# Two-layer decoder step: a convolution's norm two tiles ahead, a mixer's split output projection, expert weights into freed ring slots, and row sums by TensorE

## The chip, the cores and the metric

The kernel runs on one core of one Trainium2 chip, as one program. The metric is device time in microseconds (us). PE is TensorE, DVE VectorE, ACT ScalarE, POOL GpSimd, SP SyncE; SP issues nearly all transfers, on one hardware queue. A name ending in q (SPq) in the profile is an engine's sequencer.

## What is computed

A prompt of 512 tokens (four tiles of 128, t = 0 to 3) and 8 samples of one token (tile TT = 4) pass through two layers of width 1024, in fp32. Layer 0 mixes tokens by sliding-window attention and a matrix memory (mLSTM), layer 1 by a Conformer convolution; after each stands a hierarchical mixture of 32 experts, of which each token uses two.

```python
# layer 0, mixer
z = h @ w_in                                   # q, k, v of the window; q, k, v, gates of the memory; og
att = window_attention(...)                    # 8 heads, window 128
(c1, n1, m1), hs = lax.scan(mlstm_chunk, ...)  # memory, chunk by chunk
hs = hs * lax.rsqrt(jnp.mean(hs * hs, -1) + EPS) * g_mnorm
out_b = sigmoid(og) * hs
y = jnp.concatenate([att, out_b], -1) @ w_out  # the output projection
...
# layer 1, convolution module
a, gate = jnp.split(h @ w_pw1 + b_pw1, 2, -1)
u = a * sigmoid(gate)
y = causal_dwconv(ext, w_dw) + b_dw            # 31 taps
y = silu(layernorm(y, ln_g, ln_b))
out = y @ w_pw2 + b_pw2
...
# after each: residual, rmsnorm, router (top group, top 2 experts in it), experts, residual; then a last rmsnorm
```

The outputs are also the new window keys and values, the memory's state (p_mlstm_*, s_mlstm_*) and the convolution's last rows.

## The kernel before

The program has a function or a block for each engine and stage; their order on an engine is the order in which they are written, and semaphores tie the engines together. `wait_ge(E["x"], n)` waits for the n-th increment of x.

**Mixer** (`mixer_pe`, `mixer_act`, `mixer_dve`, `mixer_pool`). Sixteen attention steps run in a software pipeline of TURNS = 17 rounds (`score`, `turn`, `attend`), with the input projection's groups (GROUPS) and the samples' attention put between. Then the memory's four chunks c = 0 to 3 follow: `spread(c)` broadcasts gate rows over partitions (L759) and forms the state scores (L762); DVE's `weigh` makes decays, `collect(c)` the numerators (L772) and the state's update (L779), DVE's `gather` the normed output, `turn_out(c)` transposes it (L785), and `out_project(t, hf)` (L798) multiplies tile t, both attention rows (k = 0 to 3) and memory rows (k = 4 to 7), by one half of the output weight WO: eight k, which in fp32 are 16 instructions on PE. Pieces of the samples' memory (`sample_keys`, `outer(b)`, `sample_reads`, `sample_project`, L806) are set between. POOL multiplies the sigmoid gates by the norm's gain, tile by tile (L517), and PE's `sample_keys` waits for that.

**The norm before an expert layer** is class `Ffn`: `square`, `mean`, `root`, `scale`, `turn`, `copies`, `route`, and `store(sp, t)` (L297), which writes the normed rows of a tile to HBM; the experts' tokens are gathered from there. Its order of tiles is given as a list.

**Expert layers** (`moe_*`, class `Pass`). Routing on DVE gives each expert's list; POOL gathers its rows (L1752), PE multiplies by gate, up (L1618) and down (L1639), POOL scatters the weighted rows to HBM (L1749). An expert has three matrices of 2 MB; the ring holds three experts, so nine matrices. PREFETCHED says how many of the first nine are loaded before the layer begins; SP loads the remaining ones once all normed rows are stored, then one more each time a product frees a slot (`sp_rest`; all by L1543). At a layer's end `last_out` scatters, SP loads the rows of both picks for each tile (L1854), DVE sums them into X (`combine`, L1508), and ACT and DVE norm the sum (`norm1`, or the last norm).

**Convolution** (`conv_part`). The first weight comes in two halves: `load_w1(sp, 0, ...)` near the end of layer 0's experts, `load_w1(sp, 1, ...)` after the rows. PE transposes the vectors (L1917), then `glu(c)` (L2183) makes eight column blocks; taps run on PE, DVE and POOL. Then the layer norm: `means` (L2251 prompt, L2254 samples), `centre` (L2468), ACT's square (L2360), `variance` (L2263), a root, `scale` (L2480), the swish (L2367) and `project` (L2282, samples L2275), tile by tile in ORDER = [0, TT, 1, 2, 3], the variance one tile ahead.

**The end** is the same sum as after layer 0, with the last norm and stores.

## Time and profile before

| | us |
|---|---|
| median of three runs | 1717.96 |
| lowest, highest | 1712.19, 1721.13 |
| profiled execution | 1714.08 |
| its span | 1712.3 |

The profiled span falls into: the mixer and its projection up to about 358, routing to 382, expert stream 0 to 864, the head of the convolution (rows, sums, turns) to 899, gated product and taps to 1066, norm and second product to 1184, routing to 1208, expert stream 1 to 1680, the last sums to 1712. Over the span PE is busy 80%, DVE 27%, ACT 20%, POOL 18%; 477.8 MB are moved.

How to read it: a timeline row has the start, the length, engine, source line, operation, written <- read tiles, and in brackets how long the engine stood idle before it and what released it. A row of an issuing queue (SPq) is the issue, not the transfer.

### The profile page before, as it was taken

Reading aid. Unit: us, or ns where it says so; the run is one execution under the profiler, and the core shown is the slowest. Engines: PE = TensorE matmul, PEld = TensorE weight load, DVE = VectorE, ACT = ScalarE, POOL = GpSimd, SP = SyncE. Lnnn points to the kernel's source line nnn. Section 1 sums busy time; section 2 is a strip of 40 time slices with the busy share of each in tenths; the row PEclk is TensorE's granted clock in tenths of the full one; section 3 lists DMA queues with packets and bytes.
Section 4 is the critical chain, followed back from the end, with each engine's and each line's share of the span. In section 5 each row is a group of like instructions: output and inputs, shape, how many; then the busy total and the mean of one; then the engine's idle time right before and its main releaser. Section 6 shows DMA issues by size and latency. Waiting matters only on the chain. (4 is left out here: it accounts for less than half of the span.)

```text
span 1712.3 us, 20946 instructions
## 1 busy us (share of the span) xinstructions
PE 1372.7 (80%) x7966; PEld 755.2 (44%) x7966; DVE 458.3 (27%) x994; ACT 343.0 (20%) x732; POOL 305.2 (18%) x403
## 2 busy tenths in 40 slices
PE   5999989939977777777739998686799877777771
PEld 3544555625544444444424444453455444444440
DVE  1066444241100100100034987224111000100004
ACT  3144323121100000000022544442111000000002
POOL 1110010111211111111106757000121111111110
PEclk9999868869999999999969999788899999999996
DMA  7810110489999999999983005003999999999994
GB/s 206 259 51 1 19 31 13 53 342 418 419 420 420 420 421 420 420 421 420 403 303 141 0 0 203 15 13 156 379 419 419 421 421 421 419 420 419 421 409 187
DMA packets 99154, 477.80 MB, mean 279 GB/s; under 512 B 25586, under 2 KB 28690, under 8 KB 49912
## 3 DMA queue, kind: packets, MB, share of 16 engines
q1 hardware_dynamic: 86040, 452.41, 65.5%
q0 software_dynamic: 13056, 24.62, 5.3%
q8 instruction: 35, 0.57, 0.1%
q14 instruction: 23, 0.19, 0.0%
HBM read 467.24 MB, written 28.27 MB: 289 GB/s over the span
## 5 line engine op out<-in xcount | busy, mean ns | idle before, releaser
L1618 PE MATMUL psum<-ring,arena 128*64 128x256 f32 x4096 | 472.0, 385 | 94.2 <-DMA ring<-in_w_expert_up 56.2
L1618 PEld LDWEIGHTS psum<-ring,arena 128*64 128x64 f32 x4096 | 293.9, 138 | 254.7 <-DMA ring<-in_w_expert_up 78.0
L1639 PE MATMUL psum<-ring,arena 128*64 128x512 f32 x1024 | 242.3, 615 | 77.4 <-issue 75.7
L1742 POOL COPY arena<-arena 128x1 int32 (+1 forms) x122 | 23.2, 190 | 841.3 <-DVE arena L1720 645.5
L1639 PEld LDWEIGHTS psum<-ring,arena 128*64 128x64 f32 x1024 | 80.5, 140 | 194.6 <-issue 190.9
L1720 DVE COPY arena<-psum 128x512 f32<-128x512 f32 x64 | 44.3, 691 | 329.7 <-PE psum L1639 329.7
L2183 PE MATMUL psum<-arena,ring 128*128 128x512 f32 x256 | 113.2, 601 | 1.5 <-PEq L121 1.5
L1711 DVE TENSOR_TENSOR arena<-psum,arena 128x256 f32<-128x256 f32 x64 | 27.2, 424 | 304.3 <-ACT arena L1683 304.3
L2426 DVE SCALAR_TENSOR_TENSOR psum<-arena,psum 128x512 f32<-128x512 f32 x136 | 102.8, 756 | 14.4 <-PE psum L2197 9.8
L1677 ACT ACTIVATE arena<-psum 128x512 f32<-128x512 f32 x64 | 38.2, 597 | 322.1 <-PE psum L1605 322.1
L2144 POOL TENSOR_TENSOR ring<-ring 128x512 f32<-128x512 f32 x72 | 91.6, 1273 | 37.9 <-ACT ring L2324 24.3
L1714 DVE TENSOR_TENSOR arena<-arena,psum 128x256 f32<-128x256 f32 x64 | 26.9, 421 | 237.1 <-PE psum L1618 237.1
L1687 ACT ACTIVATE arena<-psum 128x256 f32<-128x256 f32 x64 | 24.6, 384 | 309.9 <-PE psum L1627 309.9
L2183 PEld LDWEIGHTS psum<-arena,ring 128*128 128x128 f32 x256 | 49.3, 193 | 63.1 <-issue 63.1
L1752 POOL DMA_INDIRECT arena<-h_rows,arena x64 | 66.9, 1045 | 54.7 <-POOL arena L1742 54.7
L1683 ACT ACTIVATE arena<-psum 128x256 f32<-128x256 f32 x64 | 24.6, 384 | 251.4 <-PE psum L1618 251.4
L1749 POOL DMA_INDIRECT y_rows<-arena x58 | 59.4, 1025 | 51.2 <-POOL arena L1742 51.2
L798 PE MATMUL psum<-ring 128*128 128x512 f32 x128 | 64.1, 659 | 0.7 <-ACT ring L889 0.7
L1605 PE MATMUL psum<-keep,arena 128*128 128x128 f32 x256 | 48.6, 313 | 19.1 <-DMA arena<-h_rows,arena 19.1
L2324 ACT ACTIVATE ring<-arena 128x512 f32<-128x512 f32 x80 | 55.3, 717 | 34.3 <-POOL ring L2144 33.5
L2282 PE MATMUL psum<-ring 128*128 128x512 f32 x128 | 59.8, 628 | 0.0
L593 PE MATMUL psum<-ring,arena 128*128 128x512 f32 x128 | 56.7, 593 | 0.0
(408 smaller groups left out, 1242.9 us busy)
## 6 DMA issues: line engine op xcount, KB each, us to landing
ring<-in_w_expert_gate SPq DMA_DIRECT2D x64, 2048.0 KB, 34.3
ring<-in_w_expert_up SPq DMA_DIRECT2D x64, 2048.0 KB, 34.5
ring<-in_w_expert_down SPq DMA_DIRECT2D x64, 2048.0 KB, 34.5
ring<-in_w_pw SPq DMA_DIRECT2D x4, 2048.0 KB, 25.1
ring<-y_rows SPq DMA_DIRECT2D x16, 512.0 KB, 6.9
ring<-in_w_in_mix SPq DMA_DIRECT2D x3, 2048.0 KB, 42.3
ring<-in_w_out_mix SPq DMA_DIRECT2D x1, 4096.0 KB, 18.7
ring<-in_w_pw SPq DMA_DIRECT2D x1, 4096.0 KB, 12.8
```

Source lines behind the costliest of these rows:

```text
L593: last = nc.tensor.matmul(P_, HT[:, k, t * 128:(t + 1) * 128], WN[:, k, 136 + w * 512:648 + w * 512], start=first, stop=end)
L798: last = nc.tensor.matmul(P[:, 4 + hf, :], mix(k)[:, t * 128:(t + 1) * 128], WO[:, k, hf * 512:(hf + 1) * 512], start=(k == 0), stop=(k == ...
L1605: last = nc.tensor.transpose(P[:, 0, c * 128:(c + 1) * 128], xk[:, c, :], ident)
L1618: last = nc.tensor.matmul(P[q * CAP:(q + 1) * CAP, bank, 0:HF], Q["xt"][:, c, h, :], w[:, h, c, q * HF:(q + 1) * HF], start=(h == 0 and c ...
L1639: last = nc.tensor.matmul(P[q * CAP:(q + 1) * CAP, 4, :], Q["hidt"][:, c, h, :], ring(u)[2][:, h, c, q * HB:(q + 1) * HB], start=(h == 0 a ...
L1749: pool.indirect_dma_start(out=y_half, out_offset=off, in_=Q["yb"][:, u, :], in_offset=None, bounds_check=2 * YROWS - 1, oob_is_err=False). ...
L1752: pool.indirect_dma_start(out=Q["xg"][:, u, :], out_offset=None, in_=h_half, in_offset=off, bounds_check=2 * TOK - 1, oob_is_err=False).th ...
L2144: G.tensor_tensor(acc, old, C["term"][:, m % 3, :], ALU.add).then_inc(F["term_used"], 2 if j == 1 else 1)
L2183: last = nc.tensor.matmul(P[:, 2 * (c % 2) + g, :], w, HT[:, k, 0:NP_], start=(k == 0), stop=(k == KT - 1))
L2282: last = nc.tensor.matmul(P[:, 4 + hf, :], C["y"][:, k, cols(t)], W2[:, k, hf * 512:(hf + 1) * 512], start=(k == 0), stop=(k == CT - 1))
L2324: nc.scalar.activation(C["term"][:, m % 3, :], C["ext"][:, c, at:at + NP_], ACT.Copy, scale=tap(c, at)).then_inc(F["term_made"], 1)
L2426: link(V.scalar_tensor_tensor(out=y, in0=C["ext"][:, c, j:j + NP_], scalar=tap(c, j), in1=y, op0=ALU.mult, op1=ALU.add))
```

## The change

It does this:
- Mixer: the gates' columns are turned at round 12, the keys' at 15, where chunk 0's broadcast goes too; chunk 0's state scores, decays and the first attention halves go into round 16. The output projection is divided: `attention_half(t, hf)` (k 0 to 3) and `state_half(t, hf)` (k 4 to 7) into the same PSUM bank. The sigmoid goes to round 12. The norm's gain is multiplied once into WO's rows 4 to 7 on POOL. The samples' last work is done before tile 3's, and the norm's order is [0, 1, 2, TT, 3].
- Weights: SP loads three of layer 0's matrices after the third state turn's queue of stores, three more after PE's last projection and before the stores of TT and 3, and one more when tiles 0 and 1 are stored (PREFETCHED 7). In layer 1 two are loaded before the last tile's store, three behind it (PREFETCHED 9).
- End of layer 0: state rows, vectors and the second half of the first convolution weight are loaded before the rows of the picks. `last_out` copies its slot before it waits for the product.
- Stage ends: tile 2 (and TT at the end) is summed by PE, as identity x X plus diagonal weights x rows, in PSUM; ACT copies it back and squares it.
- Convolution's norm: prompt's means before the samples', three centres ahead, variances two tiles ahead, arguments and swishes in halves, ORDER [0, 1, TT, 2, 3].

```diff
@@ mixer_pe
             for i in range(TURNS):
                 if i < len(STEPS):
                     score(i)
+                if i == TURNS - 1:
...
+                    state_scores(0)
...
+                    attention_half(0, 0)
                 if i:
                     turn(i - 1)
...
+                if i == 12:
+                    turn_cols()
                 if i == 15:
-                    turn_cols()
-                if i == 16:
                     turn_kout()
...
+                    broadcast(0)
+                if i == TURNS - 1:
+                    attention_half(0, 1)
                 if i:
                     attend(i - 1)
...
+            def state_half(t, hf):
+                if t == 0:
+                    pe.wait_ge(E["wo_scaled"], 1)
+                pe.wait_ge(E["outb_copied"], t + 1)
+                for k in range(4, KT):
+                    last = nc.tensor.matmul(P[:, 4 + hf, :], mix(k)[:, t * 128:(t + 1) * 128], WO[:, k, hf * 512:(hf + 1) * 512], start=False, stop=(k == KT - 1))
+                last.then_inc(E["wout"], 1)
...
             for c in range(1, TT):
-                spread(c)
...
+                broadcast(c)
+                state_scores(c)
+                state_half(c - 1, 0)
...
+                outer(2 * c - 1)
+                state_half(c - 1, 1)
...
+                numerators(c)
+                updates(c)
+                attention_half(c, 0)
+                outer(2 * c)
...
+                attention_half(c, 1)
...
                 turn_out(c)
-            out_project(TT - 1, 0)
             sample_reads()
             ffn_turn(TT - 2, 0, 1)
-            out_project(TT - 1, 1)
...
+            sample_project()
+            state_half(TT - 1, 0)
+            state_half(TT - 1, 1)
@@ mixer_pool
+            nc.gpsimd.tensor_tensor(WO[:, 4:8, :], WO[:, 4:8, :], GCOL.unsqueeze(2).to_broadcast((128, 4, D)), ALU.mult).then_inc(E["wo_scaled"], 1)
...
-            for t in range(NT):
-                q = slice(0, rows(t))
-                nc.gpsimd.tensor_tensor(M["sog"][q, t, :], M["sog"][q, t, :], M["gmr"][q, :], ALU.mult).then_inc(E["sog_scaled"], 1)
@@ SP, end of the mixer
-                for t in range(TT):
+                for t in (0, 1):
                     ffn0.store(sp, t)
+                sp.wait_ge(E["sm_c1"], NS_)
+                sp.wait_ge(E["outb_turned"], TT)
+                sp.wait_ge(out_pool, stores["pool"])
+                load_weights(sp, 0, 0, 0, weight_in, lambda i: None, (1, 2))
+                load_weights(sp, 0, 1, 1, weight_in, lambda i: None, (0,))
+                ffn0.store(sp, 2)
                 sp.wait_ge(E["wout"], 2 * TT + 1)
                 sp.wait_ge(E["sm_out"], 64)
-                sp.wait_ge(out_pool, stores["pool"])
-                load_weights(sp, 0, 0, 0, weight_in, lambda i: None, (0, 1))
+                load_weights(sp, 0, 0, 0, weight_in, lambda i: None, (0,))
+                load_weights(sp, 0, 1, 1, weight_in, lambda i: None, (1, 2))
                 ffn0.store(sp, TT)
-                load_weights(sp, 0, 0, 0, weight_in, lambda i: None, (2,))
+                ffn0.store(sp, 3)
+                ffn0.wait_stored(sp, (0, 1))
+                load_weights(sp, 0, 2, 2, weight_in, lambda i: None, (0,))
@@ moe_sp, layer 0, ahead of the rows
                     load_w1(sp, 0, w1a_in)
+                    sp.wait_ge(main_pass.s["y_done"], main_pass.at("y_done", NE - 2, 0))
...
+                        sp.dma_start(C["strows"][0:4 * ROW0, j, :], st_conv[4 * j:4 * j + 4].rearrange("b k c -> (b k) c")).then_inc(st_in, 16)
...
+                    sp.dma_start(V_[0:CK, :], A["w_dw"][0]).then_inc(vec_in, 16)
...
+                    sp.wait_ge(main_pass.s["y_done"], main_pass.at("y_done", NE - 1, 0))
+                    sp.wait_ge(main_pass.s["gate_done"], main_pass.at("gate_done", NE, 0))
+                    load_w1(sp, 1, w1b_in)
                 main_pass.await_scatters(sp, 0)
@@ moe_pe
+                def total(t):
+                    i, r, b = PE_SUMS.index(t), rows(t), bank_of(t)
...
+                    for n, (w, src) in enumerate(((ident, X[:, t, :]), (WDIAG[:, i, 0, :], comb(t, 0)), (WDIAG[:, i, 1, :], comb(t, 1)))):
...
+                        for hf in range(2):
+                            last = nc.tensor.matmul(P[0:r, b + hf, :], w[0:r, 0:r], src[0:r, hf * 512:(hf + 1) * 512], start=(n == 0), stop=(n == 2))
@@ conv_part, SP
-                    for t in ORDER:
+                    for t in ORDER[:-1]:
                         ffn1.store(sp, t)
+                    ffn1.wait_stored(sp, [TT])
+                    sp.wait_ge(F["pw_done"], pw_upto(NT))
+                    for m in (4, 5):
+                        load_weights(sp, 1, m // 3, m // 3, weight_in, lambda i: None, (m % 3,))
+                    ffn1.store(sp, ORDER[-1])
+                    for m in (6, 7, 8):
+                        load_weights(sp, 1, m // 3, m // 3, weight_in, lambda i: None, (m % 3,))
@@ conv_part, PE
                     means()
                     variance(0)
+                    variance(1)
                     for i in range(NT):
-                        if i + 1 < NT:
-                            variance(i + 1)
                         project(i)
+                        if i + 2 < NT:
+                            variance(i + 2)
@@ conv_part, DVE
-                    centre(0)
+                    for i in range(3):
+                        centre(i)
                     for i in range(NT):
-                        if i + 1 < NT:
-                            centre(i + 1)
                         scale(i)
+                        if i + 3 < NT:
+                            centre(i + 3)
```

## Rows read from the trace of the kernel before

**Rows 1.** Windows: stretch, length; busy (instructions) PE, PEld, DVE, ACT, POOL; clock, DMA share, GB/s

```profile
285.00:312.00 27.00, 26.84 (x123) 16.69 (x121) 11.95 (x39) 6.74 (x20) 3.44 (x6) 0.87 0.07 25
352.00:400.00 48.00, 22.69 (x182) 14.81 (x182) 16.89 (x68) 7.75 (x16) 4.98 (x8) 0.64 1.01 419
400.00:800.00 400.00, 326.34 (x2294) 180.75 (x2290) 41.06 (x80) 36.48 (x80) 65.56 (x108) 0.99 1.01 420
870.00:899.00 29.00, 8.69 (x40) 7.20 (x40) 15.66 (x17) 10.71 (x24) 0.00 (x0) 0.56 0.97 323
882.00:888.00 6.00, 3.34 (x15) 2.53 (x13) 5.86 (x8) 3.91 (x9) 0.00 (x0) 0.50 1.04 251
1068.00:1178.00 110.00, 91.73 (x385) 55.10 (x383) 27.82 (x42) 44.91 (x88) 0.00 (x0) 0.83 0.07 17
1213.00:1216.00 3.00, 3.00 (x28) 1.86 (x26) 0.42 (x1) 0.39 (x1) 0.00 (x0) 0.88 0.08 29
```

**Rows 2.** Chain that ended last, 1066 to 1208: start, length, what

```profile
1066.45 1.60 PE psum L2251 x2
...
1071.38 1.24 DVE ring L2468
1072.64 1.06 ACT ring L2360
1073.75 3.70 PE psum L2263 x16
...
1080.38 3.18 ACT ring L2367 x8
...
1087.34 15.66 PE psum L2282 x32
...
1159.93 13.93 PE psum L2282 x32
...
1182.10 2.62 DMA h_rows<-arena
...
1199.45 7.67 DMA arena<-h_rows,arena
```

**Rows 3.** Timeline of SP's queue, at the three hand-overs: start, length, what is issued

```profile
355.91 0.30 SPq L297 DMA_DIRECT2D h_rows<-ring  x1
...
362.99 0.37 SPq L1543 DMA_DIRECT2D ring<-in_w_expert_gate  x1
...
388.36 0.37 SPq L1543 DMA_DIRECT2D ring<-in_w_expert_gate  x1
...
870.43 5.23 SPq L1854 DMA_DIRECT2D ring<-y_rows  x10
...
1215.02 0.37 SPq L1543 DMA_DIRECT2D ring<-in_w_expert_gate  x1
```

**Rows 4.** Timeline of PE, mixer's chunks and head of the convolution

```profile
230.39 3.78 PE L759 MATMUL psum<-x,ring 4*128 4x128 f32 x16 [0.69 <-ACT ring L889]
...
311.21 0.63 PE L785 MATMUL psum<-keep,ring 128*128 128x128 f32 x4
312.53 8.83 PE L798 MATMUL psum<-ring 128*128 128x512 f32 x16 [0.69 <-ACT ring L889]
...
346.22 3.64 PE L806 MATMUL psum<-ring 128*8 128x256 f32 x64
...
896.59 1.06 PE L1917 MATMUL psum<-keep,ring 36*128 36x36 f32 x8 [3.67 <-DMA ring<-in_b_pw]
```

**Rows 5.** Timeline of POOL, before the memory's first chunk

```profile
214.92 5.28 POOL L517 TENSOR_TENSOR arena<-arena,ring 128x512 f32<-128x512 f32 x5
```

**Rows 6.** Timeline of DVE, start of routing 0 and of the row sums

```profile
358.42 0.22 DVE L1959 CAST arena<-keep 128x128 bf16<-128x128 f32 x1
...
874.07 2.62 DVE L1508 SCALAR_TENSOR_TENSOR x<-ring,arena,x 128x1024 f32<-128x1024 f32 x2 [10.65 <-DMA ring<-y_rows]
```

**Rows 7.** Source line of the expert gathers, landing times of all 64

```profile
DMA to landing us min/median/max: 4.8/6.8/8.2
```

More of the change, by code:

```diff
@@ L780, in collect, with attention_half @@
                 last.then_inc(E["upd_done"], 1)
+            def attention_half(t, hf):
+                if t:
+                    pe.wait_ge(E["wout_added"], nth_out(t - 1, hf))
+                if t == TT - 1:
+                    pe.wait_ge(E["att_copied"], len(STEPS))
+                for k in range(4):
+                    nc.tensor.matmul(P[:, 4 + hf, :], mix(k)[:, t * 128:(t + 1) * 128], WO[:, k, hf * 512:(hf + 1) * 512], start=(k == 0), stop=False)
+            def state_half(t, hf):
[5 more added lines that the diff above has]
+                last.then_inc(E["wout"], 1)
             def turn_out(c):
@@ L1818, in moe_part @@
             y_in = [[sem(f"y_in{t}_{k}") for k in range(2)] for t in range(TT)]
-            END = {n: sem("end_" + n) for n in "gain_in squares roots made".split()}
+            END = {n: sem("end_" + n) for n in "gain_in squares roots made diag pe_sums".split()}
             tiles = range(NT if final else TT)
+            PE_SUMS = [2, TT] if final else [2]
+            bank_of = lambda t: 4 + 2 * PE_SUMS.index(t)
+            by_dve = [t for t in tiles if t not in PE_SUMS]
             def wait_rows(dve, t, k):
@@ L1911, in moe_pe @@
                 more(pe, layer, lambda b: more_pass.pe(pe, b))
-                if not final:
-                    for t in tiles:
+                def total(t):
+                    i, r, b = PE_SUMS.index(t), rows(t), bank_of(t)
+                    pe.wait_ge(END["diag"], 1)
+                    wait_rows(pe, t, 0)
+                    for n, (w, src) in enumerate(((ident, X[:, t, :]), (WDIAG[:, i, 0, :], comb(t, 0)), (WDIAG[:, i, 1, :], comb(t, 1)))):
+                        if n == 2:
+                            wait_rows(pe, t, 1)
+                        for hf in range(2):
+                            last = nc.tensor.matmul(P[0:r, b + hf, :], w[0:r, 0:r], src[0:r, hf * 512:(hf + 1) * 512], start=(n == 0), stop=(n == 2))
+                    last.then_inc(END["pe_sums"], 1)
+                if not final:
+                    norm1.turn(pe, 0)
+                for t in PE_SUMS:
+                    total(t)
+                if not final:
+                    for t in range(1, TT):
                         norm1.turn(pe, t)
@@ L2023, in moe_dve @@
                 link(V.tensor_tensor(m5[:, 9, :], m5[:, 8, :], m5[:, 7, :], ALU.mult))
+                for i, t in enumerate(PE_SUMS):
+                    r = rows(t)
+                    for k in range(2):
+                        last = V.tensor_scalar(WDIAG[0:r, i, k, 0:r], ident[0:r, 0:r], m5[0:r, 8 + k, t:t + 1], None, ALU.mult)
+                last.then_inc(END["diag"], 1)
                 main_pass.dve(dve, 0)
@@ L2053, in moe_dve @@
                 summed(0)
-                for t in tiles:
-                    if t + 1 in tiles:
-                        summed(t + 1)
+                summed(1)
+                scaled(0)
+                scaled(1)
+                summed(3)
+                for t in tiles[2:]:
                     scaled(t)
@@ L2262, in variance @@
                         for k in range(CT):
-                            last = nc.tensor.matmul(P[:, 2, 0:r], ones, C["sq"][:, i % 2, k, 0:r], start=(k == 0), stop=(k == CT - 1))
+                            last = nc.tensor.matmul(P[:, 6, 0:r], ones, C["sq"][:, i % 2, k, 0:r], start=(k == 0), stop=(k == CT - 1))
                         last.then_inc(F["var_done"], 1)
@@ new lines, in sample_sums @@
+                    def sample_sums():
+                        act.wait_ge(F["pw_done"], pw_upto(ORDER.index(TT) + 1))
+                        for g in range(4):
+                            last = nc.scalar.activation(C["spw"][0:NS_, g * 256:(g + 1) * 256], P[g * 32:g * 32 + NS_, 4, 0:256], ACT.Copy)
+                        last.then_inc(F["s_out"], 1)
+                    square(0)
+                    square(1)
+                    root(0)
+                    swish(0)
+                    out_copies()
@@ L2369, in _ @@
+                    for i in range(1, NT):
+                        root(i)
+                        if i >= 3:
+                            ffn1.root(act, ORDER[i - 3])
+                        swish(i)
+                        if i + 1 < NT:
+                            square(i + 1)
+                        if ORDER[i - 1] == TT:
+                            sample_sums()
                         if i == 2:
                             act.wait_ge(F["outs_done"], 1)
-                            act.wait_ge(F["pw_done"], pw_upto(2))
@@ L2372, in _ @@
-                            for g in range(4):
-                                last = nc.scalar.activation(C["spw"][0:NS_, g * 256:(g + 1) * 256], P[g * 32:g * 32 + NS_, 4, 0:256], ACT.Copy)
-                            last.then_inc(F["s_out"], 1)
                         if i >= 2:
```

425 lines of the change are left out of this document (229 added, 196 removed).

## The prediction

> **What bounds the kernel now.** I read the windows first, a row for each stretch. From 400 to 800 us, inside the first expert layer, DMA has a share of 1.01 and moves 420 GB/s [rows 1]; the second expert layer, from 1216 to 1676, is alike. There only bytes count, and the change leaves them alone. So the time is two fixed streams plus what lies between: the mixer up to the first stream, the convolution between them, the hand-overs, and the last sums. The mixer's chunks are PE's: 26.84 of 27.00 us busy from 285 to 312 [rows 1]. The convolution up to 1066 is dense and not touched. Its norm, read from the chain of waits, is a relay over PE, ACT and DVE: from the end of the first means (1066.45 + 1.60 = 1068.05) to the first projection at 1087.34 pass 19.3 us [rows 2]. The hand-overs belong to SP's queue [rows 3].
>
> A stream counts from the moment its tenth matrix can flow, since nine fill the ring. In layer 0 that matrix is issued at 388.36, when the first gate product frees a slot [rows 3], but the queue is still full then (1.01 from 352 to 400) [rows 1]: nine matrices of 2.1 MB are 18.9 MB, 45 us at 420 GB/s, so from the first flow near 351 they end near 396. In layer 1 it is issued at 1215.02 with DMA nearly idle (0.08 from 1213 to 1216) [rows 1, 3]: there the routing decides.
>
> **Part 1, the mixer: the barrier 5 us earlier.** Scores, two attention halves of tile 0's output projection and the decays go ahead of the last attention. (The 16 instructions of one half's eight k took 8.83 us [rows 4]; two halves of four k are as much.) The five gain multiplies on POOL (5.28 us) [rows 5], which PE waited for, go away. What is added in front of the first chunk outweighs what goes behind it: following the queues I get the second chunk's broadcast at 234.7 instead of 230.39: +4.3. The chunks hold the same matmuls and PE is full, so three of them take as before some 80 us (311.21 − 230.39 = 80.8) [rows 4], a little less with the sample work better spread: the last state turn comes at 314.5. Behind it lies the gain: tile 3's attention half (another 8.83) is done already, so PE's last projection ends 29.4 us later and not 38.65 (346.22 + 3.64 − 311.21) [rows 4], and the barrier falls at 353 instead of 358. One multiply of four output-weight rows on POOL replaces the five: 4096 columns against 5 x 512 in 5.28 us, an estimate of 8.4 us, on a POOL that is idle then; it costs nothing unless it ends after the first state half (near 236). Bounds for the barrier: 9 earlier to 2 later.
>
> **Part 2, weights into freed slots, layer 0: −5, part 1 included.** Three matrices go at 315, three more behind the last projection (344), ahead of the samples' and tile 3's rows. Do rows wait behind matrices? The samples' store was issued at 355.91 behind two matrices, and the next loads, which wait for it, came at 362.99: 7.1 us [rows 3], where a store in an empty queue took 2.62 [rows 2]. So I take the queue in order. Three matrices are 6.3 MB, 15.0 us: from 344 to 359; tile 3's rows land at 362–365. DVE's routing, which began at 358.42 [rows 6], waits for them and begins 5 us later in spite of the earlier barrier. But the nine matrices have all but landed by then, and the gather meets an emptier queue (landing 4.8 at best, 6.8 at the median) [rows 7]: −2.5, between 0 and −3. Slot zero came free 29.94 us after DVE's start (388.36 − 358.42); now 363.5 + 29.9 − 2.5 = 391 against 396: the stream begins 5 us earlier. Bounds: −12 if the rows aren't held back (353 + 29.9 − 2.5 = 380, and the nine still need a few), +2 if they land at 370.
>
> **Part 3, the head of the convolution: +8.5.** Sample state rows, vectors and the second half of the first convolution weight (5.3 MB) move from behind the ten row loads of 870.43 [rows 3] to ahead of them. Before, the first sums began at 874.07 [rows 6]. With about 0.9 MB of the first half left at 864, 6.2 MB at 420 GB/s end at 878.7; two row loads and their landing give 882.5: +8.5. (At the 323 GB/s of 870 to 899 [rows 1] it is 886.) DVE then sums three tiles (2.62 each) [rows 6] instead of four. Tile 2 is PE's: 12 instructions (six fp32 matmuls) and two passes of ACT. An instruction of 512 columns takes 0.43 us at the full clock (13.93 for 32) [rows 2], twice that at half, and from 870 to 899 PE was granted 0.56 [rows 1]: 10.3 us cold, 5.2 warm. So the convolution's first matmul comes between 905 (warm) and 910 (cold) instead of 899.1. Gone are PE's wait of 3.67 for the vectors [rows 4] and 0.9 for a slot copy ahead of the last scatter; both are in that working. I take 907.6: the row's clock is nearer to the low end, but PE is busier now. Bounds −1 (rows not held back, warm) to +13 (323 GB/s, cold).
>
> **Part 4, the norm: −16.6.** Count from the first means' end, M: the first projection began at M + 19.3. After: centre 1.2, square 1.1, variance 3.7, root and reciprocal 1.7 (the 2.93 from the variance's end to the first swish, less an argument of 1.24), half an argument 0.6, four of eight swishes 1.6, and a hand-off of 0.2–0.3 between each [rows 2]: M + 11, −8.3. From 1068 to 1178 PE worked 91.73 of 110 us [rows 1]. Of the 18.3 idle, 8.8 lie ahead of the first projection; of the 9.5 behind it one hole of 4.5 remains by my count, where the last square queues behind a swish on ACT: −5.0. Then the clock: the first of four projections took 15.66, the last 13.93 [rows 2], two lie between, and the variances run cold; together 5.6 of surcharge, of which I take 3.3, since holes remain. The sum is 16.6: the last projection ends at M + 89.2, not at M + 105.8 (1159.93 + 13.93 = 1173.86). Bounds: all of it, −24; no clock and a hole as large as the old ones, −12.
>
> **Part 5, into layer 1: +3.** Two matrices go ahead of the last tile's store, 4.2 MB, 10 us, from 3.5 us after the last projection. The store landed 10.86 us after it (1182.10 + 2.62 − 1173.86) [rows 2] and will at 17.7: +6.8 for DVE's routing. The gather, which took 7.67 beside five matrices [rows 2], then meets an empty queue: −3 to −4.4, taken as −3.8. As the tenth matrix waited for the routing and not for the queue, nine early ones buy nothing themselves. Bounds −3 (the rows overtake) to +7.
>
> **Part 6, the last sums: −0.8.** The last slot copy goes ahead: −0.9. PE sums tile 2 and the samples, DVE three tiles; DVE's 5 us of sums give way to PE's cold passes and ACT's squares. Bounds −2 to +4.
>
> **Sum.** −5 + 8.5 − 16.6 + 3 − 0.8 = −10.9. The profiled execution took 1714.08 us (span 1712.3), 3.9 under the median of 1717.96. The rows are that execution's; I apply the difference to the median: 1707.
>
> A rule stands beside the queue's terms. The Trainium skill, "DMA: Bandwidth & Descriptors", section "Queues, rings and completion order", says that a DMA engine takes descriptors in ring order, yet that completion is not first in, first out per issuing engine. By its first half the sum stays 1707; by its second, rows may overtake, which is rival D. The trace's 7.1 us against 2.62 agrees with the first.
>
> **Rivals.**
> A, as summed: 1707. For it: the store behind two matrices, and PE's idle time in the norm.
> B, the hand-overs take the gain back: PE's sums stay cold and rows land late (head +11), tile 3's store cancels the mixer's gain (0), the norm keeps more of its holes (−14), into layer 1 +4, the end −1: 0, so 1718. For it: the clock of 0.56 and the 323 GB/s; against it: layer 0's tenth matrix isn't later than 396 unless the store lands after 368.
> C, slower: what is put ahead of rows moves slowly. 5.3 + 4.2 + 6.3 = 15.8 MB stand ahead of rows in three places, 37.6 us at 420 GB/s. From 882 to 888 the queue moved 251 GB/s at full share [rows 1]; at that the 15.8 MB take 62.9: +25.3, so 1732. The sum is zero at 330 GB/s, and over half a per cent slower below 280. Against it: matrices alone ran at 420.
> D, rows are not held back: head −1, layer 0 −12, layer 1 −3: −1 − 12 − 16.6 − 3 − 0.8 = −33.4, so 1685. Against it: the 7.1 us.
>
> **Chances and range.** A 0.47, B 0.22, D 0.19, C 0.12. Half a per cent (8.6 us) is about what a measurement of this kernel can tell from no change: under 1709.4 is faster, over 1726.5 slower. A spreads some 8 us: 0.31 of it faster, 0.16 the same. D is faster; B gives 0.05 faster and 0.17 the same; C is slower. That is 0.55, 0.33 and 0.12. The range takes in A, B and half of D and stops short of most of C: 1686 to 1725.
>
> **What would show it.** Right: the second chunk's broadcast near 234.7 and the last state turn near 314.5; tile 3's store landing at 362–365 with DVE starting on it; the tenth matrix issued near 391 into an idle queue; the first sums near 882 and the convolution's first matmul at 905–910; M to the first projection 11 us, to the last one's end 89; the last store landing 17–18 us after that. Wrong: row loads landing 4 us after their issue with weights queued (D); less than 330 GB/s in the three places (C); over 10 us of PE idle in the norm (part 4); a routing that begins with the barrier (part 2).

## The result: 1.1% slower, and the profile after

The changed kernel takes 1735.97 us at the median of four runs (1733.73 to 1738.60), the kernel before 1718.93 beside it: a ratio of 1.0109, with an interval of 1.0088 to 1.0129. Forecast were 1707 and a range that ended at 1725. The profiled execution took 1738.60, its span is 1736.8, 24.5 longer than the span before.

The same stages, measured in both traces (each term is the difference of two rows, before and after):

| stage | before | after | change | forecast |
|---|---|---|---|---|
| start to the last product of layer 0 | 862.7 | 871.4 | +8.7 | −5 |
| head: that product to the convolution's first matmul | 36.4 | 58.8 | +22.4 | +8.5 |
| taps, to the end of the first means, M | 168.9 | 171.6 | +2.7 | 0 |
| norm: M to the last projection's end | 105.8 | 88.3 | −17.5 | −16.6 |
| from there to the issue of layer 1's tenth matrix | 41.2 | 46.9 | +5.7 | +3 |
| from there to the last product | 465.3 | 465.0 | −0.3 | 0 |
| last sums | 32.0 | 34.9 | +2.9 | −0.8 |

The sum is +24.6. The medians are only 17.0 us apart; the rest is spread between executions, part of it in layer 0: in r2, r4 and r5 below, whose code is the change's up to there, its last product ends at 866.4 to 869.7 and not at 871.4.

The head's two ends, on PE:

```profile
867.72 3.65 PE L1693 MATMUL psum<-ring,arena 128*64 128x512 f32 x16 [0.88 <-DMA ring<-in_w_expert_down]
...
930.17 16.77 PE L2283 MATMUL psum<-arena,ring 128*128 128x512 f32 x32 [1.46 <-PEq L121]
```

The chain of waits of the changed kernel (start, length, what) has the norm, the hand-over and the end:

```profile
1099.68 2.08 PE psum L2350 x2
...
1112.80 13.97 PE psum L2390 x32
...
1176.27 13.81 PE psum L2390 x32
...
1197.69 13.15 DMA h_rows<-arena
...
1225.58 2.82 DMA arena<-h_rows,arena
...
1716.30 14.27 PE psum L1980 x24
```

M is 1099.68 + 2.08 = 1101.76; the first projection begins 11.0 later (19.3 before, [rows 2]), the last one ends at 1176.27 + 13.81 = 1190.08, M + 88.3. Behind it the last tile's store took 13.15 where it took 2.62 [rows 2]: it landed 20.8 us after the last projection, not 10.9.

SP's queue after (start, length, what is issued), at the three hand-overs of [rows 3]:

```profile
357.26 0.37 SPq L1597 DMA_DIRECT2D ring<-in_w_expert_gate  x1
...
362.29 2.15 SPq L297 DMA_DIRECT2D h_rows<-ring  x2
...
404.21 0.37 SPq L1597 DMA_DIRECT2D ring<-in_w_expert_gate  x1
...
848.97 15.86 SPq L1937 DMA_DIRECT2D ring<-in_w_pw  x2
864.88 7.38 SPq L1911 DMA_DIRECT2D ring<-in_state_conv  x2
...
876.85 9.88 SPq L1937 DMA_DIRECT2D ring<-in_w_pw  x2
886.84 12.70 SPq L1924 DMA_DIRECT2D ring<-y_rows  x10
...
1236.95 0.37 SPq L1597 DMA_DIRECT2D ring<-in_w_expert_gate  x1
```

The tenth matrix goes at 404.21 (388.36 before), the row loads at 886.84 (870.43 before) and then take 12.70 us to issue, not 5.23. SP itself is held: of the issues ahead of the rows, the two pairs of weight loads last 15.86 and 9.88 us, the pair of state rows 7.38. The first pair took as long before (15.50 us from 841.01); what is new is that the others stand between it and the rows. The windows (columns as in [rows 1]) show that the queue was idle before the tenth matrix, and what it did just ahead of the rows:

```profile
392.00:396.00 4.00, 0.07 (x1) 0.07 (x1) 2.43 (x14) 0.00 (x0) 2.13 (x4) 0.50 0.09 28
...
881.00:887.00 6.00, 0.00 (x0) 0.00 (x0) 0.00 (x0) 0.00 (x0) 0.00 (x0) 0.50 0.78 228
```

From 881 to 887 the second half of the weight is in the queue, the rows are issued only at its end, and DMA's share is 0.78, at 228 GB/s. DVE's timeline has the outcome, and a row that I hadn't looked for at all:

```profile
115.36 8.61 DVE L1201 SCALAR_TENSOR_TENSOR small<-ring,small 8x4 f32<-8x4 f32 x1
124.00 0.15 DVE L1202 TENSOR_TENSOR small<-small 8x4 f32<-8x4 f32 x1
...
902.98 2.64 DVE L1554 SCALAR_TENSOR_TENSOR x<-ring,arena,x 128x1024 f32<-128x1024 f32 x2 [30.88 <-DMA ring<-y_rows]
```

The first sums begin 31.6 us after the last product (902.98 − 871.37), before 11.4 (874.07 of [rows 6] − 862.69). And an instruction on 8 x 4 elements, 0.15 us for its neighbours, lasted 8.61. POOL's timeline at that time:

```profile
116.92 7.02 POOL L510 TENSOR_TENSOR ring<-ring,small 128x4096 f32<-128x4096 f32 x1
```

That is the gain multiply that "costs nothing" in the prediction. Both end together, at 123.94 (116.92 + 7.02) and 123.97 (115.36 + 8.61); DVE's row begins 1.56 us ahead of POOL's, and no run shows why. PE's timeline has the mixer's steps, in the order in which the forecast names them:

```profile
244.93 3.78 PE L724 MATMUL psum<-x,ring 4*128 4x128 f32 x16 [0.69 <-ACT ring L918]
...
321.66 0.66 PE L779 MATMUL psum<-keep,ring 128*128 128x128 f32 x4
...
344.43 5.74 PE L786 MATMUL psum<-ring,arena 128*8 128x256 f32 x64
350.10 7.13 PE L773 MATMUL psum<-ring 128*128 128x512 f32 x16
```

The second chunk's broadcast comes at 244.93 (forecast 234.7), the last state turn at 321.66 (314.5), and PE's last projection ends at 350.10 + 7.13 = 357.23, 35.6 behind that turn and not 29.4.

### The profile page after: what moved, and what is told of

It is laid out like the page before. It is cut to its first block and busy times, and to the rows that moved or that the text cites. A ratio compares the mean times of both kernels' runs of the same rounds, so it can differ in the third digit from the quotient of the medians.

```text
span 1736.8 us, 21022 instructions
## 1 busy us (share of the span) xinstructions
PE 1391.2 (80%) x8002; PEld 761.2 (44%) x8002; DVE 461.1 (27%) x999; ACT 343.2 (20%) x733; POOL 307.1 (18%) x399
## 5 line engine op out<-in xcount | busy, mean ns | idle before, releaser
L1765 DVE TENSOR_TENSOR arena<-psum,arena 128x256 f32<-128x256 f32 x64 | 27.2, 425 | 292.4 <-ACT arena L1737 292.4
L1741 ACT ACTIVATE arena<-psum 128x256 f32<-128x256 f32 x64 | 24.5, 383 | 307.1 <-PE psum L1681 307.1
L1737 ACT ACTIVATE arena<-psum 128x256 f32<-128x256 f32 x64 | 24.5, 383 | 249.8 <-PE psum L1672 249.8
L2390 PE MATMUL psum<-ring 128*128 128x512 f32 x128 | 55.9, 595 | 1.3 <-DVE ring L2599 1.3
L1659 PE MATMUL psum<-keep,arena 128*128 128x128 f32 x256 | 48.7, 314 | 10.2 <-DMA arena<-h_rows,arena 10.2
L918 ACT ACTIVATE ring<-psum 128x512 f32<-128x512 f32 (+10 forms) x59 | 26.6, 460 | 137.3 <-PE psum L637 59.2
```

The costliest lines, as they stand in the source:

```text
L1659: last = nc.tensor.transpose(P[:, 0, c * 128:(c + 1) * 128], xk[:, c, :], ident)
L2390: last = nc.tensor.matmul(P[:, 4 + hf, :], C["y"][:, k, cols(t)], W2[:, k, hf * 512:(hf + 1) * 512], start=(k == 0), stop=(k == CT - 1))
```

## Experiments

Four theories came out of this, one for each place where time was lost. **P**: POOL's multiply holds back a tiny DVE instruction ahead of the chunks, and through it PE. **H**: what stands ahead of the rows in the head costs more than its bytes. **F**: a store behind matrices hands its wait on to the routing. **E**: three matrices loaded early are worth time by themselves, through the 18.9 MB that must flow anyway. Their common rival is that these are side effects of a mixer that became longer, or of a norm whose gain is given back. Ratios are to the kernel before, run beside each on the same chip.

**r1_wo_act: the gain by ACT, not by POOL.**

```diff
@@ mixer_pool
-            nc.gpsimd.tensor_tensor(WO[:, 4:8, :], WO[:, 4:8, :], GCOL..., ALU.mult)
...
@@ mixer_act, rounds 13 and 14
...
+                for j in (k, k + 1):
+                    last = nc.scalar.activation(WO[:, 4 + j, :], WO[:, 4 + j, :], ACT.Copy, scale=GCOL[:, j:j + 1])
```

> The changed kernel with one part altered: the norm's gain is multiplied into the output weight by ACT (four scaled copies of 1024 columns in rounds 13 and 14) and not by POOL in one multiply of 4096. Theory P: DVE's instruction on 8x4 elements at 115.36, which took 8.61 us in the changed kernel and 0.15 before, was held by POOL's multiply (116.92 to 123.94). Then it takes 0.15 again, PE's 6.7 us of idle at 118 are gone, the last output projection ends 8 to 9 us earlier (near 348.5 instead of 357.2), DVE's routing and the first expert's gate follow, and the time falls by 7 to 9 us, to about 1728. Theory Q: the instruction waited for something else (a small load of POOL's queue, the end of its own queue): it stays at about 8.6 us, and the time at 1736.

Measured: 1726.26, ratio 1.0046 (1.0026 to 1.0065), 0.63% better than the change as it stands. DVE's timeline:

```profile
114.32 0.15 DVE L1207 SCALAR_TENSOR_TENSOR small<-ring,small 8x4 f32<-8x4 f32 x1
```

0.15 again. The broadcast came at 234.73, the last state turn at 312.1, the tenth matrix at 392.61, the last product of layer 0 at 859.41, 3.3 before that of the kernel before. So P holds, and with this one instruction moved the broadcast, the last state turn and the tenth matrix come within 2.5 us of the forecast. The head stayed at 58.5.

**r2_head: state rows, vectors and the second weight half behind the rows again.** A sketch of the edit:

```diff
-                    # state_conv, w_dw, b_dw, ln_conv_g, ln_conv_b, b_pw1, load_w1(sp, 1, w1b_in)
                 main_pass.await_scatters(sp, 0)
                 for t in range(NT): ...            # the ten row loads
+                    # the same loads
```

> The changed kernel with the loads of the sample state rows, the vectors and the second half of the first convolution weight back behind the loads of the expert rows. Theory H: those 5.3 MB in SP's one queue held the rows. Then the first row sum begins some 12 us after the last expert product's end, not 31.6; PE waits for the vectors again (3 to 4 us); the convolution's first matmul comes 40 to 43 us after the last product's end instead of 58.8, and the time falls by 16 to 19 us, to about 1719. Theory S: the sums by PE (cold, with two passes of ACT behind them) hold the head; then the rows come earlier, but the first matmul only by 5 us, and the time is about 1731.

Measured: 1713.14, ratio 0.9989 (0.9974 to 1.0005), 1.2% better than the change, some 20.6 us. SP's queue and DVE:

```profile
873.73 5.12 SPq L1912 DMA_DIRECT2D ring<-y_rows  x10
```
```profile
877.24 1.28 DVE L1554 SCALAR_TENSOR_TENSOR x<-ring,arena,x 128x1024 f32<-128x1024 f32 x1 [10.12 <-DMA ring<-y_rows]
```

The rows' issue takes 5.12 again and the sums begin 3.5 after it; the head is 37.8. H holds for the three loads together: from the last product to the first sums pass 10.9 to 11.4 us in every run with the rows first, 31.3 to 32.5 in every one with the three loads ahead. Which of them it is, r10 and r12 tell apart.

**r3_l0: layer 0's stores ahead of the three late matrices.**

```diff
                 sp.wait_ge(E["sm_out"], 64)
+                ffn0.store(sp, TT)
+                ffn0.store(sp, 3)
                 load_weights(sp, 0, 0, 0, weight_in, lambda i: None, (0,))
                 load_weights(sp, 0, 1, 1, weight_in, lambda i: None, (1, 2))
-                ffn0.store(sp, TT)
-                ffn0.store(sp, 3)
```

> The changed kernel with the stores of the samples' and tile 3's normed rows put ahead of the three matrices that follow PE's last projection in layer 0. Theory F: the rows waited in the queue behind 6.3 MB, and DVE's routing (ready at 367.2, begun at 378.4) waited for them. Then DVE begins near 367.5; the gather meets a full queue again (5 to 7 us to landing instead of 2.8); the first gate product frees its slot near 397 instead of 404.2, and the nine matrices end near 398. The time falls by 5 to 7 us, to about 1730. Theory G: the nine matrices, issued 6 us later, become the bound: the tenth flows only at 402 to 404, and the time stays within 2 us of 1736.

Measured: 1730.49, ratio 1.0081 (1.0052 to 1.0111). DVE's routing began at 367.17 (378.45 in the change; 374.33 to 377.53 in r2, r4 and r5, which have the change's layer 0), the tenth matrix went at 396.36 (404.21; 399.54 to 403.06). The last product ended at 863.24, 8.1 earlier than in the change and 3.2 to 6.5 earlier than in those three. The median moved by 0.28% (some 5 us), and the intervals overlap; the stage is clear, the whole is at the edge of what can be told. F holds in layer 0, at 3 to 8 us.

**r4_nosum: all sums by DVE, in the old order** (the order's lines are left out).

```diff
-            PE_SUMS = [2, TT] if final else [2]
+            PE_SUMS = []
```

> The changed kernel with all row sums by DVE again, after both expert layers (no sum by PE, DVE's old order). Theory H: in the head the rows are late and PE's sum costs little beside that, 2 to 4 us; at the end the sums on a cold PE cost 2.9 us against before. Together the time falls by 4 to 7 us, to about 1730. Theory S, as above: the head alone gives back 10 us or more, so 1723 or less. Theory N: the two sums are even and the 2.9 us at the end come from the rows' landing; then the time stays within 2 us of 1736.

Measured: 1723.87, ratio 1.0036 (1.0021 to 1.0052). The head is 53.4 (58.8), the tail 32.0 (34.9): 8.3 in the two places where PE summed. The median fell by 0.73%, 12.5 us, nearly to the time of S, but S wanted 10 us or more of it from the head, which gave 5.4. Layer 0, the taps and the way into layer 1 were each 1 to 2 us shorter in this run, and that part I can't assign to the edit.

**r5_l1: layer 1's last store ahead of all five late matrices.**

```diff
                     for t in ORDER[:-1]: ffn1.store(sp, t)
...
-                    for m in (4, 5): load_weights(...)
                     ffn1.store(sp, ORDER[-1])
-                    for m in (6, 7, 8): load_weights(...)
+                    for m in (4, 5, 6, 7, 8): load_weights(...)
```

> The changed kernel with tile 3's store in layer 1 ahead of all five late matrices, as before the change. Theory F (rows wait in the queue behind the two matrices): the store lands 10 to 11 us after the last projection's end and not 20.8, DVE's routing begins 9 to 10 us earlier, the gather meets a full queue again (7 to 8 us instead of 2.8), so the first expert starts 4 to 5 us earlier: 1731, or 0.3% under the changed kernel. Theory G: routing and gather are even because what the rows gain the gather loses; then within 2 us of the changed kernel.

Measured: 1729.42, ratio 1.0086 (1.0063 to 1.0109). From the last projection to the tenth matrix pass 41.3 us, as before the change (41.2), where the change takes 46.9 (r1 to r4: 44.7 to 47.2). F holds in layer 1, at 5.6 us; the medians' intervals overlap.

**r6_all: the five edits together**, and **r7_norm: the kernel before with the norm's part alone.** The diff of r7 is that of the norm (ORDER, centres, variances, halves of arguments and swishes) on the kernel before.

> The changed kernel with all five parts undone together that the runs before and this one undo singly: gain by ACT, convolution's loads behind the rows, rows ahead of the three matrices in layer 0 and ahead of the two in layer 1, all row sums by DVE. What stays is the mixer's split projection, the three early matrices of layer 0, and the convolution's norm. If the parts are independent but for the head (where the late rows cover the sum by PE), the mixer is even with before (0 to -4) and the norm gives its 17: 0.988 to 0.992 of before, 1695 to 1702. Rival: the parts hang together (the rows in layer 0 behind matrices cost only because the mixer was late), and the whole gives no more than -8: 0.995.

> The kernel before with the convolution's norm alone changed (means, three centres ahead, variances two tiles ahead, arguments and swishes in halves, order 0, 1, TT, 2, 3, the sums' banks). From the end of the first means to the end of the last projection 88 to 89 us instead of 105.8; the rest is the kernel before. Theory: the norm's gain is all kept, 16 to 18 us: 0.990 to 0.9905 of before, 1699 to 1701. Rival: without the other parts the hand-over into layer 1 gives some of it back (the nine matrices, issued only after the last store, become the bound): 6 to 12 us, 0.993 to 0.9965.

Measured: r6 takes 1689.19, ratio 0.9846 (0.9816 to 0.9876); r7 takes 1697.84, ratio 0.9898 (0.9878 to 0.9917). In r7 M to the last projection's end is 88.6 and all other stages stand within 1 us of the kernel before: the norm's gain reaches the end in full, 17 of 17 us. r6 adds 0.5% to it: its last product of layer 0 ends at 854.97 (r7 862.13), the other stages are alike. So the theory that the norm's gain was given back falls.

**r8_swap: r6, and the first chunk's turned output ahead of the first outer product.**

```diff
+            turn_out(0)
             outer(0)
-            turn_out(0)
```

> As r6_all, and on PE the first chunk's output turn stands ahead of the samples' first outer product, which waited 5.17 us for DVE's sample weights (put behind the chunk's output there). The turn then starts as the output is made, some 2.5 us earlier, and the second chunk with it. Theory: the mixer is PE's and queue order's, so the barrier comes 2 to 3 us earlier and the time is 2 to 3 us under r6_all. Rival: the outer product then holds the second chunk's broadcast as long (PE's queue), or the stream's start is held by the nine matrices: within 1 us of r6_all.

Measured: 1685.87, ratio 0.9828 (0.9808 to 0.9848). The second chunk's broadcast comes at 231.8 (r6 234.2), the last product at 851.49 (r6 854.97). r10 and r12, which have this mixer too, end layer 0 at 849.67 and 850.56. r8 has the lowest median of the study, 1.7% ahead of the kernel before and 2.8% ahead of the change; the intervals of r6, r11 and r12 overlap with its.

**r9_noearly: r8 without early matrices; all nine behind the stores.**

```diff
-                load_weights(sp, 0, 0, 0, weight_in, lambda i: None, (1, 2))
-                load_weights(sp, 0, 1, 1, weight_in, lambda i: None, (0,))
                 ffn0.store(sp, 2)
...
-                load_weights(sp, 0, 0, 0, weight_in, lambda i: None, (0,))
-                load_weights(sp, 0, 1, 1, weight_in, lambda i: None, (1, 2))
+                load_weights(sp, 0, 0, 0, weight_in, lambda i: None, (0, 1, 2))
+                load_weights(sp, 0, 1, 1, weight_in, lambda i: None, (0, 1, 2))
```

> As r8_swap, but without early matrices in layer 0: all nine are issued behind the last rows' stores, from about 351 us. Theory E: what the early three give is that the tenth matrix can flow when its slot is free (384.5) instead of after the other nine (18.9 MB, 45 us from 351: 396 to 397). Then the first expert's chain stays as in r8_swap, the expert stream 0 ends 11 to 12 us later, and the time is 11 to 12 us over r8_swap: 1697, 0.990 of before, as much as the norm alone. Rival: the stream is bound by routing there, and the loss is under 3 us.

Measured: 1699.43, ratio 0.9898 (0.9869 to 0.9928). Windows from 384 to 388, of r9 and then of r8:

```profile
384.00:388.00 4.00, 4.00 (x34) 2.41 (x32) 0.00 (x0) 0.19 (x2) 0.54 (x1) 0.79 1.00 410
```
```profile
384.00:388.00 4.00, 4.00 (x37) 2.44 (x34) 0.42 (x1) 0.39 (x1) 0.00 (x0) 1.00 0.73 235
```

r9 issues its tenth matrix only 3.5 later than r8 (387.95, 384.47), but into a queue that is still full; in r8 the first nine have landed and the tenth flows at once. The last product is 9.6 later (861.04, 851.49). E holds.

**r10_small: r8 with state rows and vectors ahead of the rows, the weight half behind. r12_vec: the vectors alone ahead.** A sketch of both edits:

```diff
                     load_w1(sp, 0, w1a_in)
+                    sp.wait_ge(main_pass.s["y_done"], main_pass.at("y_done", NE - 2, 0))
+                    # r10 only: the two loads of state_conv (0.98 MB)
+                    # r10 and r12: w_dw, b_dw, ln_conv_g, ln_conv_b, b_pw1 (36 rows, 0.15 MB)
                 main_pass.await_scatters(sp, 0)
```

> As r8_swap, but the sample state rows and the vectors (1.1 MB) are loaded ahead of the expert rows, as in the changed kernel, and only the second half of the first convolution weight (4.2 MB) behind them. Theory by bytes: 1.1 MB at the 240 to 300 GB/s of that stretch hold the rows by 4 us; PE no longer waits for the vectors (3 to 4 us before), and the whole is within 2 us of r8_swap. Rival: SP is held while it issues them (in the changed kernel the two loads of state rows took 7.4 us to issue behind the first weight), so the rows come 6 to 8 us later than in r8_swap and the time is 4 us or more over it.

> As r8_swap, but the vectors alone (0.16 MB, in five loads of 1 to 31 rows) are loaded ahead of the expert rows; the sample state rows and the second half of the weight behind them. In r10_small, with state rows and vectors ahead, the first row sum began 24.1 us after the last product's end and not 10.9, though 1.1 MB are 2.6 us at 420 GB/s. If the state rows (two loads of 120 rows of 4 KB) hold the queue, the rows come here as in r8_swap (10 to 12 us after the last product), PE's wait of 4.14 us for the vectors is gone, and the time is 2 to 4 us under r8_swap, 0.981 of before. If the vectors hold it (loads of few rows), the first sum begins 20 us or more after the last product, and the time is 5 us or more over r8_swap, 0.986.

Measured: r10 1694.28, ratio 0.9863 (0.9828 to 0.9897); r12 1688.36, ratio 0.9841 (0.9808 to 0.9874). SP's queue in r10, and a window of it:

```profile
843.21 7.39 SPq L1917 DMA_DIRECT2D ring<-in_state_conv  x2
...
858.27 10.05 SPq L1927 DMA_DIRECT2D ring<-y_rows  x10
```
```profile
855.00:861.00 6.00, 0.00 (x0) 0.00 (x0) 0.00 (x0) 0.00 (x0) 0.00 (x0) 0.50 0.58 198
```

SP's queue in r12, and DVE's first sums:

```profile
844.09 5.79 SPq L1916 DMA_DIRECT2D ring<-in_w_dw  x1
...
857.89 6.08 SPq L1924 DMA_DIRECT2D ring<-y_rows  x10
```
```profile
868.45 2.64 DVE L1560 SCALAR_TENSOR_TENSOR x<-ring,arena,x 128x1024 f32<-128x1024 f32 x2 [17.16 <-DMA ring<-y_rows]
```

From the last product to the first sums pass 10.9 us in r8, 17.9 with the vectors ahead (r12), 24.1 with the state rows too (r10), and 31.6 with the weight half as well (the change). In r12 the rows were issued 7.3 us after the last product, as in r8 (857.89 and 858.84), yet the first sums came 10.6 us after that and not 3.6. The delay is not SP's there, and hardly in r10 (issued 8.6 after); of the weight half's 7.5, however, 6.9 are SP's, which issues the rows 15.5 us after the last product in the change. So 0.15 MB cost 7.0, 0.98 MB 6.2, and 4.2 MB 7.5, where 420 GB/s gives 0.4, 2.3 and 10.0. The state rows' 6.2 is with the vectors already ahead; alone they weren't run. Of r10's theories neither holds: the rows came 13.2 us later and not 4, and not because SP issued them later. Neither theory of r12 had it: the vectors don't cost nothing, and they aren't the whole. Of the 7.0 the head keeps 4.3 (40.2 in r12, 35.9 in r8): PE no longer waits 4.14 for the vectors, but DVE waits 0.86 and 0.81 again between the rows.

**r11_split: r8 with the gain on POOL again, in 16 pieces of 256 columns.**

```diff
-            # r8: ACT scales WO in rounds 13 and 14
+            for p in range(16):
+                nc.gpsimd.tensor_tensor(WO[:, 4 + p // 4, q], WO[:, 4 + p // 4, q], ..., ALU.mult)
```

> As r8_swap, but POOL multiplies the output weight by the gain, in 16 instructions of 256 columns instead of ACT's four (or the changed kernel's one of 4096). Theory P: POOL holds DVE's two-input instructions for the length of one instruction of its own; with 0.44 us a piece no DVE instruction waits longer than about half a microsecond, a few of them wait, and the time is within 3 us of r8_swap. Rival: DVE waits for the whole of POOL's work whatever the pieces (7 us): the second chunk's broadcast and the barrier come 7 to 9 us later, and the time is 6 to 9 us over r8_swap.

Measured: 1689.93, ratio 0.9849 (0.9816 to 0.9882), the span 3.8 over r8's. DVE's small instructions and POOL's pieces:

```profile
115.70 0.61 DVE L1204 SCALAR_TENSOR_TENSOR small<-ring,small 8x4 f32<-8x4 f32 x1
116.34 0.15 DVE L1205 TENSOR_TENSOR small<-small 8x4 f32<-8x4 f32 x1
116.53 0.54 DVE L1206 TENSOR_TENSOR small<-small,ring 8x4 f32<-8x4 f32 x1
```
```profile
117.26 9.62 POOL L512 TENSOR_TENSOR ring<-ring,small 128x256 f32<-128x256 f32 x16
```

A DVE instruction now waits for one piece (9.62 / 16 = 0.60), not for the whole multiply. The pairing goes by the lengths and not by the starts: DVE's first held instruction is over at 116.31, before the trace has POOL's first piece. The broadcast comes at 237.0, between r8's 231.8 and the change's 244.9: each stall is as long as one POOL instruction, but several together cost 5.2 us there. The time lies a little beyond the 3 us of P and short of the rival's 6 to 9.

## Why the prediction was wrong, and where it was right

**Right: the order of the queue and the norm.** A store behind matrices waits for them. Tile 3's store landed near 378.4, 21.1 us after the matrices ahead of it were issued at 357.26; forecast were 18 to 21 (362–365 after 344). DVE's waits show it as one entry:

```profile
DVE arena L2040 <- DMA h_rows<-ring: 11.1, 1, 11.1
```

Rival D, rows that overtake, fell with that. The norm gave −17.5 against −16.6, M + 11.0 to the first projection against M + 11, and M + 88.3 to the end against M + 89.2. The window of the norm shows its two halves, fewer holes and more clock:

```profile
1102.00:1190.00 88.00, 81.55 (x343) 48.03 (x344) 25.34 (x43) 45.44 (x89) 1.13 (x2) 0.92 0.09 22
```

PE is idle for 6.5 of 88 us (18.3 of 110 before), and its clock was granted at 0.92 of 2.4 GHz, before 0.83 [rows 1].

**Wrong: the sentence of part 1 on POOL.** "On a POOL that is idle then; it costs nothing unless it ends after the first state half" looked at POOL's own waiting only. The multiply took 7.02 (estimate 8.4) and cost 10.2 at the second chunk's broadcast (244.93 against 234.73 in r1; 7.3 to 9.1 by r2 to r5, which have it too), since DVE, which makes what PE waits for, stood still meanwhile. With it on ACT the forecast's 234.7 was met to 0.1, in r6 to 0.5, and 314.5 came as 312.1. The Trainium skill, "SBUF — State Buffer", section "SBUF: two separate sides", says that VectorE with two SBUF inputs and a GpSimd instruction that reads SBUF share one pair of ports as an exclusive lock: who starts first has it for the whole instruction, and the other is blocked entirely. The trace agrees on the length, with 8.61 beside 7.02, and r11 agrees with "for the whole instruction", 0.61 beside pieces of 0.60; the blocked instruction here had 32 elements. On who starts first it doesn't, as DVE's row begins before POOL's. The runs show that the multiply holds DVE, and not that it does so through the ports. The prediction had asked who waits for POOL, and not which DVE instructions run beside it.

**Wrong in size: part 1's end.** From the last state turn to the end of the last projection pass 35.6, not 29.4. The samples' projection stood last, behind tile 3's, and now stands ahead of it: 5.74 for 64 instructions where it took 3.64 [rows 4]. The window:

```profile
332.00:345.00 13.00, 11.89 (x59) 10.96 (x63) 2.35 (x13) 1.32 (x3) 0.00 (x0) 0.50 1.07 183
```

The clock is 0.50, the level of 1.2 GHz, though PE is busy for 11.89 of 13 us. 2.1 of the 6.2 are that row; the rest I haven't split. Both misses together make the last projection 13.3 later (357.2 against 343.9), the tenth matrix 13.2 later (404.21 against 391), and layer 0 +8.7 instead of −5 (+3.7 to +7.0 in r2, r4 and r5): the rest of part 2's sum held.

**Wrong in size, and the largest miss: part 3.** I priced 5.3 MB by bytes at 420 GB/s, and bounded that by 323 GB/s; the head came out at +22.4 and not +8.5. By the ladder of r8, r12, r10 and the change, the 4.2 MB of weights cost less than their bytes (7.5), the 1.1 MB of state rows and vectors 13.2 and not 2.7. The head lost 11.8 beyond the forecast on the rows, and 2.1 on the sums: from the first sums to the first matmul passed 27.2, forecast 25.1 (907.6 − 882.5). PE's rows show what its sums took:

```profile
912.58 3.26 PE L1980 MATMUL psum<-x,keep 128*128 128x512 f32 x4
915.67 3.60 PE L1980 MATMUL psum<-ring,arena 128*128 128x512 f32 x8
```

6.7 for 12 instructions (granted clock 0.79 in that stretch), inside the 5.2 to 10.3 of the prediction; but DVE, which summed alone in r4, took 20.9 from first sum to first matmul, 6.3 less. That the sums were no gain even when they went as priced is the step that failed there. At the end the same: 14.27 for 24 instructions in the chain, and +2.9 where −0.8 was forecast.

**Rival C** had the sign, and with 1732 nearly the time, at 0.12, but by luck in good part: the 7 to 10 us of POOL's multiply aren't in C, and the slow bytes that it has in two hand-overs weren't slow. It spoke of bytes that move at 251 GB/s in three places. In the head its number fits (5.3 MB at 251 GB/s are 21.1 us, the sums came 20.2 later), its mechanism doesn't: by the ladder the small loads cost more than that and the weight half less. The low rates just ahead of the rows, 0.78 at 228 GB/s in the change and 0.58 at 198 in r10, say nothing of the loads either; r8, with nothing ahead, has less in a window placed as r10's:

```profile
856.00:862.00 6.00, 0.00 (x0) 0.00 (x0) 0.00 (x0) 0.00 (x0) 0.00 (x0) 0.50 0.46 149
```

In layer 0 and layer 1 the matrices cost what A said. The row that should have given it more weight is the one it was built on: the 251 GB/s [rows 1] fell in the time in which the same loads stood in the queue of the kernel before, issued from 875.71 to 878.68, behind the rows, where they held up nothing that was needed first.

**Part 5** was +5.7, not +3: the store landed 20.8 after the last projection (17.7), the gather gave 4.85 back (7.67 to 2.82; forecast 3.8). **Part 6**: above. Taps: +2.7, unforecast; the same stretch took 168.4 to 172.3 among the runs, without a pattern that I could tie to an edit, so it stays open.

The errors have one thing in common: each edit was costed by the queue that it is in, and the cost came from what it shares with others: DVE held by POOL (r1), the rows behind small loads and behind SP's issue (r12, the change), DVE's sums given to a PE with a clock of 0.79.

## What to carry to other kernels

Before an operation goes to an idle POOL, list every DVE instruction that runs in the same microseconds, the smallest too, and who waits for them; if the two overlap, give it to ACT, or cut it into pieces as short as the stall that can be borne. Put what the next stage needs first at the head of a queue, and don't price a load that stands ahead of it by its bytes alone: 0.15 MB cost 7 us here. Early loads pay where the queue is the limit (r9), and only if nothing that is needed sooner is issued behind them; where a change has several parts, build each alone, for here two good parts, the norm (−17.5) and the mixer with its early matrices (layer 0 ends 7.2 earlier in r6 than in r7), were hidden by four bad ones.

## What the runs showed of the hardware

- A 32-element DVE instruction lasted 8.61 us beside a POOL instruction of 7.02, and 0.61 when that was cut into sixteen of 0.60; without it on POOL 0.15 (r1).
- Small loads ahead of the rows delay these far beyond their bytes: 7.0 us for 0.15 MB in loads of 1 to 31 rows, 6.2 for 0.98 MB in two of 120 rows. In r12 SP issued the rows as soon as in r8, so that delay lies behind SP's issue. Nor was the queue short of rate:

```profile
860.00:868.00 8.00, 0.00 (x0) 0.00 (x0) 0.00 (x0) 0.00 (x0) 0.00 (x0) 0.50 1.01 374
```

  That is 3.0 MB before the first sum of r12 (868.45), which needs at most two row loads, 1.05 MB: later rows came in while a piece of the first was still missing. In the change, at the rows' end, DMA's share is one sixteenth:

```profile
907.00:912.00 5.00, 1.19 (x6) 1.19 (x7) 4.58 (x6) 1.79 (x6) 0.00 (x0) 0.50 0.06 26
```

  One engine's worth of work is still going on for 5 us when the rest is done. The Trainium skill, "DMA: Bandwidth & Descriptors", section "Why a DMA increments its semaphore by 16 and not by 1", says that a transfer is spread over the largest number of engines up to 16 that divides its slowest dimension; 31 rows would go over one. An estimate by that page and the 420 GB/s: the 31 rows of w_dw, 0.127 MB at a sixteenth of the rate, keep one engine for 4.8 us. That is of the size of the 7.0 and of the stretch at 0.06; no view here names the engine or the load that it worked on, so this cause is argued, with two windows that fit it, and not shown. Why the state rows cost 6.2 more stays open.
- Issuing two loads kept SP for up to 15.86 us (15.50 for the same two in the kernel before), and everything behind them on SP waited as long. The row names nothing that it waited for.
